# Making a seven-product pair of the first two up-projection blocks of each MLP in a two-layer decoder trunk

## The chip, the cores and the metric

The kernel runs on one core of one Trainium2 chip, in one launch. The time is device time in microseconds. Three runs of the kernel before took 1977.52, 1977.60 and 1978.59 us, median 1977.6 us. TensorE is called PE below, VectorE DVE, ScalarE ACT, GpSimd POOL and SyncE SP.

## What is computed

The input is one sequence of 256 tokens with 2048 features, in float32. Two layers are applied: x = x + differential attention, x = x + MLP, then a shared latent K/V, x = x + latent attention, x = x + MLP, and a last norm. The change touches only the two MLPs:

```
def sq_relu_mlp(h, w_up, w_down):
    return jnp.square(jax.nn.relu(h @ w_up)) @ w_down

x = x + sq_relu_mlp(rms_norm(x, mlp_norm_g[l]), w_up[l], w_down[l])      # l = 0, 1
```

w_up is 2048 x 8192 and w_down is 8192 x 2048, so each MLP reads 128 MB of weights, and each weight is used for only 256 tokens.

## The kernel before, in words

**Products.** A block is one product of the 256 tokens (two tiles of 128) with 2048 rows and 512 columns of weights. Activations and weights are each held as a high part (fp32r, written by ACT) and a low part (what is left, written by DVE), and PE makes three matmuls for each pair: high x high, high x low, low x high (lines 622 to 624). A block has eight halves of two 128-row chunks. A half is 2 chunks x 2 token tiles x 3 = 12 matmuls of 512 columns. PE is fed the activations as the weights that it loads, and the weight matrix as the moving operand.

**The flow of the weights.** SP loads a quad (512 rows x 512 columns, 1024 KB) into one of four slots of `raw`. ACT copies each half of it to `whi` (`split`), DVE subtracts to `wlo` (`split`), and PE waits for the low part (`lo_ready`) ahead of each half. `whi` and `wlo` hold four halves, so ACT's split of a half waits until PE has done the half four before. All four engines run orders written out by hand, and each executes its own order strictly. SP's order is the order of the quads, with the small moves between them.

**Seven products instead of eight.** Where two blocks of 512 columns form a pair, one quad of each (512 rows of the two blocks) is multiplied in a group of seven products instead of eight, from sums of parts (`seven`, FORMS). Every form has 2 chunks x 3 = 6 matmuls of 512 columns (lines 820 to 822), so a group has 42 where the plain halves have 48. DVE makes four sums of weights (`w_sum` and two in place in `raw`, lines 2218, 2221, 2228, 2232) and seven low parts (lines 2201, 2207), ACT seven high parts (lines 1401, 1405). The first thing that DVE's `seven` does is to wait for both quads of the group. The forms of the activations are made once for each MLP: four sums on DVE, `form_high` on ACT and `form_low` on DVE. Four of the forms go to shared banks (`side`), which ACT copies out (L1539) and DVE combines by four dependent sums (`combine`, L2175).

**One MLP.** The 8192 hidden columns are four quarters of four blocks. For each quarter there are up-projection blocks 0 to 3 and then four down-projection blocks. In the kernel before, up blocks 0 and 1 of quarter 0 are plain (`block_tok`). Blocks 2 and 3 are a pair, `up_pair(0, 1)`. In quarters 1 to 3 both `up_pair(q, 0)` and `up_pair(q, 1)` are pairs. In an `up_pair` the group stands after six halves of the first block, and six plain halves follow it. Its rows are those of quad 0 of the activations.

**After a block of a pair.** For the first block DVE adds the shared part to the bank `acc[1]` (`sum_first`, L2320), which releases that bank. ACT makes relu and square (`square_first`, L1460 and L1455), DVE turns the result (`up_turn`, L2304), SP moves it in four DMAs of 128 KB (`move_quads`, L459), and ACT and DVE then write its high and low part into `opB`. For the second block it is `sum_second` (L2328) and `square_second`. For the plain blocks of quarter 0 one ACT read of the bank does it (`drain_up`, L1447).

**The place of the moves in SP's order.** `move_quads(q, 0)` and `move_quads(q, 1)` stand in the list of `up_pair(q, 1)`: behind the fourth and the sixth quad, and for q = 0 the first of them behind the second quad. The fifth quad of that list is the one of slot 0, which the group of `up_pair(q, 1)` needs.

Of the kernel before, what the change touches and what calls it, by code (L numbers as in the profile page):

```python
# [28 lines left out]
F32 = mybir.dt.float32  # L29
# [3 lines left out]
ACT = mybir.ActivationFunctionType  # L33
# [59 lines left out]

def groups_of(l):

    made = [("out", l), ("up", l, 0, 1)]
    for q in range(QUARTERS - 1):
        made += [("first", l, q), ("down", l, q, 0), ("down", l, q, 1), ("up", l, q + 1, 0), ("up", l, q + 1, 1)]
    return made + [("first", l, QUARTERS - 1)]
# [49 lines left out]
def trunk(nc, x, positions, a_w_qkv, a_lambda, a_w_o, w_dkv, w_ukv, b_w_dq, b_w_uq, b_w_o, w_up, w_down,  # L149
# [11 lines left out]
    with ExitStack() as ctx:  # L161
# [218 lines left out]
        def _(sp):  # L380

            def quad(b, r, src, first=False, later=0):

                if not first:
                    sp.wait_ge(lo_ready, 8 * b + 2 * r - 6 + later)
                sp.dma_start(raw[:, r, 0:src.shape[1], 0:src.shape[2]], src).then_inc(raw_ready[r], 16)
# [62 lines left out]
            def mlp(l, v_in):  # L449
                def move_quads(q, j):  # L450

                    n = JB * (QUARTERS * l + q) + j
                    sp.wait_ge(sqT_done, n + 1)
                    if n:
                        sp.wait_ge(hid_lo, 2 * n)
                    if j == JB - 1:
                        sp.wait_ge(form_step, 4 * (FORM_SETS * l + 2 * q + 2) + 4)
                    for a in range(4):
                        sp.dma_start(quads_moved[:, :, a, :], quads[32 * a:32 * a + 32, :]).then_inc(sq_moves, 16)  # L459

                def first_down(q):

                    b = B_MLP[l] + 2 * JB * q + JB
                    for k, (j, r) in enumerate(DOWN_FIRST + ((0, 2), (1, 2)) + DOWN_LAST):
                        src = W_DOWN[l][:, KC * q + 4 * r:KC * q + 4 * r + 4, NB * j:NB * j + NB]
                        quad(b + k // 4, k % 4, src)
                        if k in (3, 5):
                            move_quads(q, JB - 2 + k // 4)

                def pair(q):  # L470

                    b = B_MLP[l] + 2 * JB * q + JB + 2
                    order = ((2, 0), (2, 1), (2, 2), (3, 2), (3, 0), (2, 3), (3, 3), (3, 1))
                    for i, (j, r) in enumerate(order):
                        src = W_DOWN[l][:, KC * q + 4 * r:KC * q + 4 * r + 4, NB * j:NB * j + NB]
                        quad(b + i // 4, i % 4, src, later=int(i in (0, 6)))

                def up_pair(q, i, after_pair=False):

                    b = B_MLP[l] + 2 * JB * q + 2 * i  # L480
                    order = ((0, 1), (0, 2), (0, 3), (0, 0), (1, 0), (1, 1), (1, 2), (1, 3))
                    for k, (j, r) in enumerate(order):
                        col = D * q + NB * (2 * i + j)
                        src = W_UP[l][:, 4 * r:4 * r + 4, col:col + NB]
                        quad(b + k // 4, k % 4, src, later=int(k == 7 or after_pair and k == 1))
                        if i and k in (1 if q == 0 else 3, 5):
                            move_quads(q, k // 4)

                for j in range(2):
                    for r in range(4):  # L490
                        quad(B_MLP[l] + j, r, W_UP[l][:, 4 * r:4 * r + 4, NB * j:NB * j + NB])
                        if (j, r) in ((0, 2), (1, 0)):
                            move_chunk(v_in + JB - 2 + j)
                up_pair(0, 1)
                for q in range(QUARTERS - 1):
                    first_down(q)
                    pair(q)
                    up_pair(q + 1, 0, after_pair=True)
                    up_pair(q + 1, 1)
                q = QUARTERS - 1  # L500
                first_down(q)
                for j in range(2, JB):
                    for r in range(4):
                        src = W_DOWN[l][:, KC * q + 4 * r:KC * q + 4 * r + 4, NB * j:NB * j + NB]
                        quad(B_MLP[l] + 2 * JB * q + JB + j, r, src, later=int(j == 2 and r == 0))
                        if l == 0 and j == 3 and r in (1, 3):
                            move_chunk(V_MLP0 + r // 2)
# [90 lines left out]
        def _(pe):  # L598
# [50 lines left out]
            def chunks_of(buf, c0, n=2):  # L649
                return [[buf[:, c0 + c, i, :] for i in range(2)] for c in range(n)]  # L650
# [220 lines left out]
            def mlp(l, v_in):  # L871
# [17 lines left out]
                def up_pair(q, i):  # L889

                    b = B_MLP[l] + 2 * JB * q + 2 * i
                    uses = [u[k] + U_QUARTER * q + i for k in range(2)]
                    for hf in range(6):
                        half_tok(b, hf, 1, chunks_of(opA, 4 + 2 * hf), first=hf == 0, uses=uses[1])
                    shares_free(SHARE["up", l, q, i])
                    pe.wait_ge(form_lo, FORM_SETS * l + 2)
                    seven(GROUP["up", l, q, i], b, 6, opA, 0, x_forms, uses[0], True, SHARED + ("B21", "T4"))
                    for hf in range(6):
                        half_tok(b + 1, hf + 2, 0, chunks_of(opA, 4 + 2 * hf), first=hf == 0, last=hf == 5, uses=uses[0],
                                 starts=(False, True))  # L900

                for j in range(2):
                    block_tok(B_MLP[l] + j, 1 - j, u[1 - j], opA, ready=None if j else opA_ready(v_in))
                up_pair(0, 1)
                def first_down(q):

# [192 lines left out]
        def _(act):  # L1099
# [40 lines left out]
            def used(b):  # L1140

                act.wait_ge(pe_halves, 8 * b + 8)
# [291 lines left out]
            def mlp(l, v_in, v_out, nxt, squares_from):  # L1434
# [5 lines left out]
                    fn(opB[:, 4 * j:4 * j + 4, 0, :].rearrange("p f (a n) -> p f a n", n=32), sqT,  # L1440
                       ACT.Copy).then_inc(hid_hi, 1)

                def drain_up(j):

                    s = 1 - j
                    used(B_MLP[l] + j)
                    fn(squares, turn_order(acc[s][:].rearrange("p t n -> p (t n)")), ACT.Relu).then_inc(drained[s], 2)  # L1447
                    act.wait_ge(drained[s], 2 * u[s] + 2)
                    square()

                def turn_order(sums):
                    return sums.rearrange("p (q r c) -> p q c r", c=4, r=32)

                def square():
                    fn(squares, squares, ACT.Square).then_inc(sq_done, 1)  # L1455
# [96 lines left out]
                body(B_MLP[l], {7: lambda: x_hi(v_in + JB - 1, G_MLP[l])})  # L1552
                drain_up(0)
                body(B_MLP[l] + 1, {3: lambda: form_high(x_forms[0], FORM_SETS * l + 1), 6: lambda: hid_high(0, 0)})
                drain_up(1)
                up_pair(0, 1, "plain")
                for q in range(QUARTERS - 1):
                    first_down(q)
                    pair(q)
# [194 lines left out]
        def _(dve):  # L1754
# [540 lines left out]
            def mlp(l, v_in, v_out, nxt):  # L2295
# [18 lines left out]
                def sum_first(q, i):  # L2314

                    dve.wait_ge(shared_sums, 4 * SHARE["up", l, q, i] + 3)
                    dve.wait_ge(sq_moves, 64 * (JB * (QUARTERS * l + q) + 2 * i))
# [32 lines left out]

                def x_form_sums():

                    tt_(act_whole, opA[:, 0:4, 0, :].bitcast(F32), opA[:, 0:4, 1, :].bitcast(F32),
                        ALU.add).then_inc(act_rebuilt, 1)
                    dve.wait_ge(act_rebuilt, 2 * l + 2)
                    form_sums(act_whole.rearrange("p f (a n) -> p f a n", n=32), FORM_SETS * l + 1)
# [66 lines left out]
                def up_pair(q, i, follows):  # L2423
# [25 lines left out]
                    for hf in range(3):  # L2449
                        split(b + 2, hf)  # L2450

                body(B_MLP[l], {7: lambda: x_lo(v_in + JB - 1, G_MLP[l]), 8: lambda: stream_stats(2 * l + 1, True),
                                9: x_form_sums})
                body(B_MLP[l] + 1, {3: lambda: up_turn(0, 0), 4: lambda: form_low(x_forms, FORM_SETS * l + 1), 6: lambda: hid_low(0, 0)})
                up_pair(0, 1, "plain")
                for q in range(QUARTERS - 1):
                    sum_second(q, 1)
                    first_down(q)
# [258 lines left out]
```

## Time and profile before

| | |
|---|---|
| median of three runs | 1977.6 us |
| profiled execution, own time | 1977.89 us |
| span of its profile | 1975.9 us |
| PE busy | 1966.4 us, 9068 matmuls |
| DVE busy | 1679.9 us |
| ACT busy | 1229.9 us |
| mean DMA rate | 212 GB/s |

A busy share is an average over the whole span, and the ends of matmuls are modelled, so a PE row of 0.39 us overlaps the next. The distance between the starts of two matmuls is what one costs. The stretch that the change touches is the first 90 us of each MLP. The first MLP starts on PE at 378.99 us, the second 912.08 us later.

### The profile page before, as it was taken

Reading aid. Unit: us, or ns where it says so; the run is one execution under the profiler, and the core shown is the slowest. Engines: PE = TensorE matmul, PEld = TensorE weight load, DVE = VectorE, ACT = ScalarE, POOL = GpSimd, SP = SyncE. Lnnn points to the kernel's source line nnn. Section 1 sums busy time; section 2 is a strip of 40 time slices with the busy share of each in tenths; the row PEclk is TensorE's granted clock in tenths of the full one; section 3 lists DMA queues with packets and bytes.
Section 4 is the critical chain, followed back from the end, with each engine's and each line's share of the span. In section 5 each row is a group of like instructions: output and inputs, shape, how many; then the busy total and the mean of one; then the engine's idle time right before and its main releaser. Section 6 shows DMA issues by size and latency. Waiting matters only on the chain.

```text
span 1975.9 us, 24462 instructions
## 1 busy us (share of the span) xinstructions
PE 1966.4 (100%) x9068; PEld 1639.2 (83%) x9068; DVE 1679.9 (85%) x2053; ACT 1229.9 (62%) x1579; POOL 34.3 (2%) x45
## 2 busy tenths in 40 slices
PE   9999999999999999999999999999999999999998
PEld 7888888888888888888888998888888888888887
DVE  7789997878988998898886787977998898898886
ACT  6555555656667566656656665656566666666663
POOL 0000000000000000000000000000000000000000
PEclk9999999999999999999999999999999999999999
DMA  8655546766787587677666554676587678658663
GB/s 304 217 171 184 178 169 198 232 203 215 224 242 232 190 242 241 211 232 225 224 219 208 147 152 138 224 237 224 188 230 239 226 226 240 210 204 256 216 233 117
DMA packets 269406, 418.23 MB, mean 212 GB/s; under 512 B 18801, under 2 KB 88817, under 8 KB 269297
## 3 DMA queue, kind: packets, MB, share of 16 engines
q1 hardware_dynamic: 262800, 401.06, 62.2%
q0 software_dynamic: 3456, 12.58, 3.5%
q10 hardware_dynamic: 3040, 3.15, 0.5%
q8 instruction: 66, 1.08, 0.2%
q14 instruction: 44, 0.35, 0.0%
HBM read 379.00 MB, written 2.10 MB: 193 GB/s over the span
## 4 chain that ended last, share of the span: by engine, by line
PE 97%; issue 2%; DVE 0%; ACT 0%; POOL 0%; POOLq 0%; DVEq 0%; ACTq 0%
PE acc L622 23%; PE acc L624 23%; PE acc L623 23%; PE side L821 3%; PE side L822 3%; PE side L820 3%; PE acc L820 3%; PE acc L822 3%; PE acc L821 2%; PE acc L642 2%; PE acc L643 2%; PE acc L644 2%; PE acc L980 1%; PE acc L982 1%; PE acc L981 1%
## 5 line engine op out<-in xcount | busy, mean ns | idle before, releaser
L1127 ACT ACTIVATE whi<-raw 128x1024 fp32r<-128x1024 f32 x556 | 570.1, 1045 | 319.6 <-PE acc L624 251.7
L1774 DVE TENSOR_TENSOR wlo<-raw,whi 128x1024 fp32r<-128x1024 f32 x556 | 659.1, 1204 | 108.8 <-ACT whi L1127 107.2
L622 PE MATMUL acc<-whi,opA 128*128 128x512 f32 (+2 forms) x1072 | 414.8, 387 | 0.0
L624 PE MATMUL acc<-whi,opA 128*128 128x512 f32 (+2 forms) x1072 | 414.0, 386 | 0.0
L623 PE MATMUL acc<-wlo,opA 128*128 128x512 f32 (+2 forms) x1072 | 413.8, 386 | 0.0
L622 PE MATMUL acc<-whi,opB 128*128 128x512 f32 x944 | 368.7, 391 | 0.0
L624 PE MATMUL acc<-whi,opB 128*128 128x512 f32 x944 | 367.6, 389 | 0.0
L623 PE MATMUL acc<-wlo,opB 128*128 128x512 f32 x944 | 367.3, 389 | 0.0
L624 PEld LDWEIGHTS acc<-whi,opA 128*128 128x128 f32 x1072 | 201.3, 188 | 40.3
L622 PEld LDWEIGHTS acc<-whi,opA 128*128 128x128 f32 x1072 | 201.3, 188 | 40.1 <-issue 0.3
L623 PEld LDWEIGHTS acc<-wlo,opA 128*128 128x128 f32 x1072 | 201.4, 188 | 40.0
L624 PEld LDWEIGHTS acc<-whi,opB 128*128 128x128 f32 x944 | 177.2, 188 | 37.1
L622 PEld LDWEIGHTS acc<-whi,opB 128*128 128x128 f32 x944 | 177.2, 188 | 36.7 <-DVE wlo L1774 0.3
L623 PEld LDWEIGHTS acc<-wlo,opB 128*128 128x128 f32 x944 | 177.2, 188 | 36.5
L1405 ACT ACTIVATE whi<-raw 128x1024 fp32r<-128x1024 f32 x108 | 114.3, 1058 | 104.2 <-PE acc L624 60.2
L1401 ACT ACTIVATE extra_hi<-raw 128x1024 fp32r<-128x1024 f32 x72 | 75.7, 1052 | 120.6 <-PE side L822 120.6
L2207 DVE TENSOR_TENSOR wlo<-raw,whi 128x1024 fp32r<-128x1024 f32 x108 | 131.6, 1218 | 0.0
L2201 DVE TENSOR_TENSOR extra_lo<-raw,extra_hi 128x1024 fp32r<-128x1024 f32 x72 | 87.9, 1221 | 16.6 <-ACT extra_hi L1401 16.4
L2304 DVE STREAM_TRANSPOSE o_sb<-junk 128x1024 f32<-128x1024 f32 x32 | 39.8, 1243 | 44.9 <-ACT junk L1455 44.9
L642 PE MATMUL acc<-whi,opA 128*128 128x512 f32 x184 | 72.0, 391 | 0.3 <-DVE wlo L1774 0.2
L643 PE MATMUL acc<-wlo,opA 128*128 128x512 f32 x184 | 71.7, 389 | 0.0
L644 PE MATMUL acc<-whi,opA 128*128 128x512 f32 x184 | 71.6, 389 | 0.0
(385 smaller groups left out, 2824.6 us busy)
## 6 DMA issues: line engine op xcount, KB each, us to landing
raw<-in_w_up SPq DMA_DIRECT2D x128, 1024.0 KB, 6.0
raw<-in_w_down SPq DMA_DIRECT2D x128, 1024.0 KB, 5.1
raw<-in_a_w_qkv SPq DMA_DIRECT2D x44, 1024.0 KB, 5.1
prob<-o_sb SPq DMA_DIRECT2D x168, 128.0 KB, 2.6
raw<-in_a_w_o SPq DMA_DIRECT2D x16, 1024.0 KB, 5.1
raw<-in_b_w_o SPq DMA_DIRECT2D x16, 1024.0 KB, 5.1
raw<-in_w_ukv SPq DMA_DIRECT2D x32, 256.0 KB, 4.1
xs<-junk POOLq DMA_DIRECT2D x12, 512.0 KB, 5.5
```

The lines of the kernel that those rows point to most:

```text
L622: mm(o, a_hi, w_hi, start=start, stop=False)
L623: mm(o, a_hi, w_lo, start=False, stop=False)
L624: done = mm(o, a_lo, w_hi, start=False, stop=last and c == chunks - 1)
L642: mm(o, a_hi, whi[:, place, :], start=start, stop=False)
L643: mm(o, a_hi, wlo[:, place, :], start=False, stop=False)
L644: done = mm(o, a_lo, whi[:, place, :], start=False, stop=end)
L820: mm(o, a_hi, hi[:, place + c, :], start=first and c == 0, stop=False)
L822: done = mm(o, a_lo, hi[:, place + c, :], start=False, stop=last and c == 1)
L1127: done = fn(whi[:, place:place + ch, 0:n], raw[:, r, c0:c0 + ch, 0:n], ACT.Copy)
L1405: fn(whi[:, 2 * (hf % 4):2 * (hf % 4) + 2, :], source[f], ACT.Copy).then_inc(hi_ready, 1)
L1774: done = tt_(wlo[:, place:place + ch, 0:n], raw[:, r, c0:c0 + ch, 0:n], whi[:, place:place + ch, 0:n].bitcast(F32), ALU.subtract)
L2207: tt_(wlo[:, places, :], src, whi[:, places, :].bitcast(F32), ALU.subtract).then_inc(lo_ready, 1)
```

## The change

The first two up blocks of each MLP become `up_first`, a pair of its own. PE makes six halves of block 0, four halves of block 1, then the group of seven on quad 3, then the last two halves of block 1. The activations' forms are now made from quad 3 (chunks 12 to 15) and not quad 0, so every `up_pair` takes quad 3 for its group too and the other quads in rising order. `drain_up` is gone. ACT copies the shared parts behind the high part of the next block's first half; on DVE the low parts of the last half of the pair and of the next block's first half stand ahead of `combine` and `sum_first`. `up_pair(0, 1)` now follows a pair ("up"), so it holds `sum_second`, `square_second` and the writing of block 0's result to `opB`. In SP's list the first moves of quarter 0 now stand behind the fourth quad.

```diff
-    made = [("out", l), ("up", l, 0, 1)]
+    made = [("out", l), ("up", l, 0, 0), ("up", l, 0, 1)]
...
# SP
-                    order = ((0, 1), (0, 2), (0, 3), (0, 0), (1, 0), (1, 1), (1, 2), (1, 3))
+                    order = ((0, 0), (0, 1), (0, 2), (0, 3), (1, 3), (1, 0), (1, 1), (1, 2))
...
-                        if i and k in (1 if q == 0 else 3, 5):
+                        if i and k in (3, 5):
                             move_quads(q, k // 4)
...
-                up_pair(0, 1)
+                for k, (j, r) in enumerate(((0, 0), (0, 1), (0, 2), (1, 0), (1, 1), (0, 3), (1, 3), (1, 2))):
+                    quad(B_MLP[l] + k // 4, k % 4, W_UP[l][:, 4 * r:4 * r + 4, NB * j:NB * j + NB])
+                    if k in (2, 4):
+                        move_chunk(v_in + JB - 2 + k // 4)
+                up_pair(0, 1, after_pair=True)
...
# PE
-                for j in range(2):
-                    block_tok(B_MLP[l] + j, 1 - j, u[1 - j], opA, ready=None if j else opA_ready(v_in))
+                def up_first():
+                    b, ready = B_MLP[l], opA_ready(v_in)
+                    for hf in range(6):
+                        ready(hf)
+                        half_tok(b, hf, 1, chunks_of(opA, 2 * hf), first=hf == 0, uses=u[1])
+                    for hf in range(4):
+                        half_tok(b + (hf + 6) // 8, (hf + 6) % 8, 0, chunks_of(opA, 2 * hf), first=hf == 0, uses=u[0])
+                    ready(6)
+                    ready(7)
+                    shares_free(SHARE["up", l, 0, 0])
+                    pe.wait_ge(form_lo, FORM_SETS * l + 2)
+                    seven(GROUP["up", l, 0, 0], b + 1, 2, opA, 12, x_forms, None, True, SHARED + ("B21", "T4"))
+                    for hf in (6, 7):
+                        half_tok(b + 1, hf, 0, chunks_of(opA, 2 * hf - 4), last=hf == 7)
...
# ACT
-                drain_up(0)
-                body(B_MLP[l] + 1, {3: lambda: form_high(x_forms[0], FORM_SETS * l + 1), 6: lambda: hid_high(0, 0)})
-                drain_up(1)
-                up_pair(0, 1, "plain")
+                    split(b + 1, 0)
+                    form_high(x_forms[0], FORM_SETS * l + 1)
+                    split(b + 1, 1)
+                    seven(GROUP["up", l, 0, 0], b + 1, 2, (1, b + 1), (2, b + 1), {})
+                    split(b + 1, 6)
+                    split(b + 1, 7)
+                    split(b + 2, 0)
+                    act.wait_ge(pe_halves, 8 * b + 14)
+                    for k in range(4):
+                        fn(up_shared[k], side[k], ACT.Copy).then_inc(shared_copied, 1)
+                    split(b + 2, 1)
+                    square_first(0, 0)
+                    split(b + 2, 2)
+                up_pair(0, 1, "up")
...
# DVE
+                    stream_stats(2 * l + 1, True)
+                    x_form_sums()
+                    split(b + 1, 0)
+                    form_low(x_forms, FORM_SETS * l + 1)
+                    seven(GROUP["up", l, 0, 0], b + 1, 2, (1, b + 1), (2, b + 1), 8 * b + 8,
+                          {"first sum": lambda: split(b + 1, 1)})
+                    split(b + 1, 6)
+                    split(b + 1, 7)
+                    split(b + 2, 0)
+                    combine(SHARE["up", l, 0, 0], up_shared)
+                    sum_first(0, 0)
+                    split(b + 2, 1)
+                    up_turn(0, 0)
+                    split(b + 2, 2)
+                up_pair(0, 1, "up")
```

## Rows read from the trace of the kernel before

**Rows 1.** The page: busy times, granted clock in 40 slices, chain that ended last.
```profile
PE 1966.4 (100%) x9068; PEld 1639.2 (83%) x9068; DVE 1679.9 (85%) x2053; ACT 1229.9 (62%) x1579; POOL 34.3 (2%) x45
...
PEclk9999999999999999999999999999999999999999
...
PE 97%; issue 2%; DVE 0%; ACT 0%; POOL 0%; POOLq 0%; DVEq 0%; ACTq 0%
```

**Rows 2.** Waits of PE, first and last of three: total us, times, longest us.
```profile
PE side L675 <- DVE junk L1929: 1.1, 1, 1.1
...
PE acc L642 <- DVE wlo L1774: 0.2, 1, 0.2
```

**Rows 3.** PE's timeline, first MLP: start us, length us, instruction.
```profile
378.99 0.39 PE L622 MATMUL acc<-whi,opA 128*128 128x512 f32 x1
...
391.46 0.39 PE L623 MATMUL acc<-wlo,opA 128*128 128x512 f32 x1
...
441.63 0.40 PE L820 MATMUL acc<-whi,opA 128*128 128x512 f32 x1
...
448.57 0.39 PE L622 MATMUL acc<-whi,opA 128*128 128x512 f32 x1
```

**Rows 4.** DVE's timeline, first up block; last row: the same in the second MLP.
```profile
392.36 1.67 DVE L1822 SCALAR_TENSOR_TENSOR opA<-prob,gains_x,opA 128x256 fp32r<-128x256 f32 x4
...
395.09 0.15 DVE L1828 TENSOR_REDUCE xms<-xss 128x2 f32<-128x8 f32 x1
...
397.80 1.22 DVE L2353 TENSOR_TENSOR attn_both<-opA 128x1024 f32<-128x1024 f32 x1
...
400.53 1.22 DVE L1774 TENSOR_TENSOR wlo<-raw,whi 128x1024 fp32r<-128x1024 f32 x1
...
1309.88 1.22 DVE L2353 TENSOR_TENSOR attn_both<-opA 128x1024 f32<-128x1024 f32 x1
```

**Rows 5.** ACT's timeline after the group of up_pair(0, 1); in brackets idle and releaser.
```profile
448.83 1.06 ACT L1127 ACTIVATE whi<-raw 128x1024 fp32r<-128x1024 f32 x1 [1.14 <-PE acc L822]
449.80 0.58 ACT L1539 ACTIVATE junk<-side 128x512 f32<-128x512 f32 x1
...
457.11 2.06 ACT L1460 ACTIVATE junk<-o_sb 128x1024 f32<-128x1024 f32 x1 [1.77 <-DVE o_sb L2320]
459.20 1.06 ACT L1455 ACTIVATE junk<-junk 128x1024 f32<-128x1024 f32 x1
```

**Rows 6.** DVE's timeline there.
```profile
451.87 0.69 DVE L2175 TENSOR_TENSOR junk<-junk 128x512 f32<-128x512 f32 x1 [0.72 <-ACT prob L1539]
...
454.66 1.22 DVE L1774 TENSOR_TENSOR wlo<-raw,whi 128x1024 fp32r<-128x1024 f32 x1
455.80 1.22 DVE L2320 TENSOR_TENSOR o_sb<-acc,junk 128x1024 f32<-128x1024 f32 x1
...
460.29 1.25 DVE L2304 STREAM_TRANSPOSE o_sb<-junk 128x1024 f32<-128x1024 f32 x1 [2.15 <-ACT junk L1455]
```

**Rows 7.** SP's timeline in up_pair(1, 1): the moves and the quads behind them.
```profile
587.59 2.60 SPq L459 DMA_DIRECT2D prob<-o_sb  x4
590.25 3.69 SPq L386 DMA_DIRECT2D raw<-in_w_up  x2
```

**Rows 8.** DVE's timeline there: turn, first sum of the group, low parts.
```profile
586.32 1.25 DVE L2304 STREAM_TRANSPOSE o_sb<-junk 128x1024 f32<-128x1024 f32 x1 [2.15 <-ACT junk L1455]
...
596.58 1.23 DVE L2218 TENSOR_TENSOR attn_both<-raw 128x1024 f32<-128x1024 f32 x1 [3.04 <-issue]
...
598.89 1.18 DVE L1774 TENSOR_TENSOR wlo<-raw,whi 128x1024 fp32r<-128x1024 f32 x1
...
602.26 1.22 DVE L1774 TENSOR_TENSOR wlo<-raw,whi 128x1024 fp32r<-128x1024 f32 x1
```

**Rows 9.** Waits of DVE's first group sum: total us, times, longest.
```profile
DVE attn_both L2218 <- issue: 17.2, 6, 3.2
```

**Rows 10.** Quads issued from 355 to 470 us, from issue to landing.
```profile
DMA to landing us min/median/max: 5.0/5.5/9.3
```

More of the change, by code:

```diff
@@ L485, in up_pair @@
                         quad(b + k // 4, k % 4, src, later=int(k == 7 or after_pair and k == 1))
-                        if i and k in (1 if q == 0 else 3, 5):
+                        if i and k in (3, 5):
                             move_quads(q, k // 4)
-                for j in range(2):
[L490 to L493, printed above, removed]
-                up_pair(0, 1)
+                for k, (j, r) in enumerate(((0, 0), (0, 1), (0, 2), (1, 0), (1, 1), (0, 3), (1, 3), (1, 2))):
[3 more added lines that the diff above has]
+                up_pair(0, 1, after_pair=True)
                 for q in range(QUARTERS - 1):
@@ L893, in up_pair @@
                     for hf in range(6):
-                        half_tok(b, hf, 1, chunks_of(opA, 4 + 2 * hf), first=hf == 0, uses=uses[1])
+                        half_tok(b, hf, 1, chunks_of(opA, 2 * hf), first=hf == 0, uses=uses[1])
                     shares_free(SHARE["up", l, q, i])
                     pe.wait_ge(form_lo, FORM_SETS * l + 2)
-                    seven(GROUP["up", l, q, i], b, 6, opA, 0, x_forms, uses[0], True, SHARED + ("B21", "T4"))
+                    seven(GROUP["up", l, q, i], b, 6, opA, 12, x_forms, uses[0], True, SHARED + ("B21", "T4"))
                     for hf in range(6):
-                        half_tok(b + 1, hf + 2, 0, chunks_of(opA, 4 + 2 * hf), first=hf == 0, last=hf == 5, uses=uses[0],
+                        half_tok(b + 1, hf + 2, 0, chunks_of(opA, 2 * hf), first=hf == 0, last=hf == 5, uses=uses[0],
                                  starts=(False, True))
-                for j in range(2):
-                    block_tok(B_MLP[l] + j, 1 - j, u[1 - j], opA, ready=None if j else opA_ready(v_in))
+                def up_first():
[12 more added lines that the diff above has]
+                        half_tok(b + 1, hf, 0, chunks_of(opA, 2 * hf - 4), last=hf == 7)
+                up_first()
                 up_pair(0, 1)
@@ L1441, in hid_high @@
                        ACT.Copy).then_inc(hid_hi, 1)
[L1443 to L1449, printed above, removed]
                 def turn_order(sums):
@@ L1550, in last_gains, with up_first @@
                     act.dma_start(g_high, final_norm_g[D // 2:D].partition_broadcast(P)).then_inc(g_high_in, 16)
-                body(B_MLP[l], {7: lambda: x_hi(v_in + JB - 1, G_MLP[l])})
-                drain_up(0)
-                body(B_MLP[l] + 1, {3: lambda: form_high(x_forms[0], FORM_SETS * l + 1), 6: lambda: hid_high(0, 0)})
-                drain_up(1)
-                up_pair(0, 1, "plain")
+                def up_first():
+                    b = B_MLP[l]
+                    for hf in range(3, 8):
+                        split(b, hf)
+                    x_hi(v_in + JB - 1, G_MLP[l])
+                    split(b + 1, 0)
[11 more added lines that the diff above has]
+                    split(b + 2, 2)
+                up_first()
+                up_pair(0, 1, "up")
                 for q in range(QUARTERS - 1):
@@ L2316, in sum_first @@
                     dve.wait_ge(shared_sums, 4 * SHARE["up", l, q, i] + 3)
-                    dve.wait_ge(sq_moves, 64 * (JB * (QUARTERS * l + q) + 2 * i))
+                    if l or q or i:
+                        dve.wait_ge(sq_moves, 64 * (JB * (QUARTERS * l + q) + 2 * i))
                     if q and i == 0:
@@ L2351, in x_form_sums @@
                 def x_form_sums():
-                    tt_(act_whole, opA[:, 0:4, 0, :].bitcast(F32), opA[:, 0:4, 1, :].bitcast(F32),
+                    tt_(act_whole, opA[:, 12:16, 0, :].bitcast(F32), opA[:, 12:16, 1, :].bitcast(F32),
                         ALU.add).then_inc(act_rebuilt, 1)
@@ L2450, in up_pair, with up_first @@
                         split(b + 2, hf)
[L2452 to L2455, printed above, removed]
+                def up_first():
+                    b = B_MLP[l]
+                    for hf in range(3, 8):
+                        split(b, hf)
+                    x_lo(v_in + JB - 1, G_MLP[l])
+                    stream_stats(2 * l + 1, True)
[12 more added lines that the diff above has]
+                    split(b + 2, 2)
+                up_first()
+                up_pair(0, 1, "up")
                 for q in range(QUARTERS - 1):
```

## The prediction, made before the changed kernel was run

> **What bounds the kernel now.** I read the page first. PE is busy for 1966.4 of 1975.9 us, the chain that ended last is 97% PE, and the granted clock stands in the top tenth in all 40 slices [rows 1]. Next the waits of PE: three in the whole kernel, the longest 1.1 us, the shortest 0.2, none at a line of an MLP's products [rows 2]. So nothing but PE's own products costs time now. A product less is worth its spacing, and every wait that the change gives PE adds in full. Then the timelines of PE, ACT, DVE and SP, to see how far ahead of PE the other engines run.
>
> **The products (a gain).** A plain product costs (391.46 - 378.99) / 55 = 0.2267 us, a half of twelve 2.72 us. In a group 30 products take 448.57 - 441.63 = 6.94 us, 0.2313 us each, so a group of 42 takes 9.71 us where the eight rows of products before, 48 plain ones, took 10.88 [rows 3]. The gain is 1.17 us for each MLP, 2.3 us for both. The bounds are 1.17 and 1.36 (were the six products simply left out). I take 1.17, since it was measured in a group. PE would then show 9056 products.
>
> **The front of the new pair (nothing, barely).** The group stands ten halves behind the start of the MLP, 27.2 us, and its forms come from the chunks that arrive last. I laid DVE's new order end to end from 392.36, where the low parts of the last activations begin: 1.6 us for them and 0.6 for the statistics (the row of 395.09 and its two followers), then 2.73 for the form sums (397.80 to 400.53) [rows 4]. That gives 397.3. Behind it stand, one every 1.14 us (454.66 to 455.80 [rows 6]): low part of half 8, form_low, first sum, low part of half 9, second sum, B22, T1, third sum, B21, fourth sum, B11. So B11, the eleventh, starts at 397.3 + 11.4 = 408.7 and ends at 409.9. PE wants it at 378.99 + 27.2 + 3 x 1.39 = 410.35. That leaves 0.4 us, with the load ahead of the product (below) 0.2; T1 and B21 before it have more, and each form behind it gains 0.25. ACT's high parts are due one place ahead and its list is shorter, so DVE sets this. I put the front at nothing. If each hand-over between engines costs more than I allow, it costs a few tenths for each MLP; the upper bound is 1.0, the lower 0, since PE can't run ahead of its own products.
>
> **The back of the new pair (the loss).** Here the order matters. Two plain halves follow the group, where six follow it in every up_pair. But the whole treatment of block 0 hangs on the end of the group's last form, T4. From the end of T4, by rows of the same work behind the group of up_pair(0, 1):
>
> - ACT is released: 448.83 - 448.57 = 0.26 [rows 3, 5]. In the new order the copies come right then.
> - four copies until DVE's combine starts: 451.87 - 449.80 = 2.07 [rows 5, 6]
> - combine: 454.66 - 451.87 = 2.79 [rows 6]
> - sum_first until relu starts: 457.11 - 455.80 = 1.31 [rows 5, 6]
> - relu 459.20 - 457.11 = 2.09; square until the turn starts 460.29 - 459.20 = 1.09 [rows 5, 6]
>
> The turn of block 0 so starts 9.61 us behind the end of T4. In SP's order the first moves now stand ahead of the fifth quad of up_pair(0, 1), and DVE's group in that pair waits for this quad before anything else. The same order stands in quarters 1 to 3, which gives its prices:
>
> - turn to moves: 587.59 - 586.32 = 1.27; moves to the quad: 590.25 - 587.59 = 2.66 [rows 7, 8]
> - quad to DVE's first sum: 596.58 - 590.25 = 6.33 [rows 7, 8]. That DVE waited for just this quad shows in "3.04 <-issue", six times in the kernel, once for each such pair [rows 8, 9].
> - first sum, a turn and a low part: the low part of half 4 of the block is written at 598.89 + 1.18, 3.49 behind the first sum [rows 8]
>
> Sum: 9.61 + 1.27 + 2.66 + 6.33 + 3.49 = 23.36 us from the end of T4 until half 4 of the next block can be multiplied. I add 0.2 for the load ahead of the first product (no row shows it bare; bounds 0 and 0.3). PE gets there after six halves, 6 x 2.72 = 16.32. So PE stands still for 7.2 us in this stretch. Some 1.1 us of that already falls on the first half of the pair, because its bank acc[1] is freed only by sum_first (0.26 + 2.07 + 2.79 + 1.22 = 6.3 behind T4, wanted at 5.44), and the larger rest, near 6, falls ahead of half 4. Half 5 is late again. DVE needs a low part of block 0's result, the second sum and the low part, 602.26 - 598.89 = 3.37 [rows 8], where a half lasts 2.72: 0.7 more. Behind it the pair is like all others. B22's low part then follows 1.14 behind half 5's, where PE takes 2.72 for that half, and the low parts of the forms that follow are 1.14 or 2.28 apart against 1.39 on PE: I count no further wait, with some tenths of margin only.
>
> What hides behind this: DVE's and ACT's other added work (three low parts, four sums, combine, two more adds; three high parts, four copies, longer relus) is on the path only where listed. The group rows of quad 3 in the other up_pairs change no count, slot or wait: nothing. SP's quads for the new pair stand in the same slots and places as before; the two of the group are issued near 387 (two quads behind the moves that end there) and DVE wants them at 399.6; the slowest landing in the stretch is 9.3 [rows 10], so they are hidden. DVE is what waits for the late quad; queued behind it are the turn of block 1 and the low parts of halves 4 and 5, and PE waits for these. SP's own queue behind the moves holds this quad and the next; both only run late together.
>
> **The sum.** For each MLP 7.2 + 0.7 - 1.17 = 6.8 us more, for two 13.6. The second MLP's ACT, DVE and SP rows stand as the first's do, 912.08 us later (1309.88 - 397.80 [rows 4]), so I count it alike. The profiled execution took 1977.89 us, 2.0 over its span: 1991.5. It lies 0.3 over the median shown, so a median would be 1991.2. Bounds: the quad's landing is the unsure term. It took 6.33 here and from 5.0 to 9.3 over the stretch [rows 10], but the far ends belong to quads alone in the queue and to the second of two issued together. From 5.4 to 7.4 is what I allow for a quad behind moves, with the next issued 0.5 us behind it: -1.9 to +2.1 for both MLPs, and the front's 0 to 1 each. The likeliest case runs from 1989 to 1995.
>
> **Rivals.**
> - *A. The wait is covered* (not slower). In quarters 1 to 3 the same order of moves and quad makes DVE wait for 3 us and PE for nothing [rows 2, 9]. For it: the code of SP is the same. Against it: there the turn starts 4.6 us ahead of the end of the pair (T4 to turn 460.29 - 448.57 = 11.7, T4 to the end 16.3), here 9.61 - 5.44 = 4.2 us behind it, 8.8 later. PE wants half 4 there at 586.32 + 4.6 + 4 x 2.72 = 601.8 and the low part is written at 600.07 [rows 8], so its margin, less the load, is 1.5 us. It decides at that: a turn up to 1.5 us later costs nothing, and I find 8.8 (8.8 - 1.5 = 7.3, the 7.2 of above by another way). If it held, only the products would count: 1977.9 - 2.3 = 1975.5.
> - *B. Part of the wait.* If the hand-overs behind T4 are shorter in the new order or DVE has slack that I don't see, so that half of the 15.8 us of waits stays away: 1977.9 + 7.9 - 2.3 = 1983.5. For it: the durations are taken from another place in the order. Against it: each step of the chain waits for the one before, and no row of them varies by more than some hundredths (the turn that waited 2.15 us for the square in rows 6 waited 2.15 again in rows 8).
> - *C. The clock falls in the long wait.* PE's standstill of about 6 us ahead of half 4 has no like in the trace: the longest wait is 1.1 us, and the granted clock never left its upper level [rows 1, 2]. If PE comes back at 1.2 instead of 2.4 GHz, the twelve products of half 4 take 5.44 instead of 2.72 us, of which 0.7 would have been waited anyway: 2.0 more for each MLP, 1991.5 + 4.0 = 1995.5. If two halves ran so, 2.7 more each time, it would be near 2001. For it: the wait is five times the longest one so far. Against it: no row.
>
> The Trainium skill, "TensorE: Matmul & The Clock Gate", Part 1, says that the array's clock is halved once the engine has been idle and is given back only after it has been busy again. By that rule case C would be the rule and not the exception. No run here shows it.
>
> **How the numbers follow.** The likeliest case (both waits, upper clock) 0.64; C 0.18; B 0.09; A 0.08; the gain somewhere larger than the products 0.01. The time is 1991.3. From 1986 to 1997 it holds the first case, most of C and the upper part of B. A measurement of this kernel tells about 0.2% from no change, 4 us. A is within 0.2%, B mostly slower: faster 0.02, same 0.09, slower 0.89.
>
> **What would show it.** In the trace of the changed kernel, for each MLP: PE waiting for a low part of plain splits (L1774's successor) once for about 6 us and once for 0.7, ahead of halves 4 and 5 of the third up block; about 1 us ahead of that block's first half, released by DVE's sum_first; DVE's first group sum of up_pair(0, 1) idle for about 5 us with the quad's landing behind it, and so eight such waits where there were six; a quad issued just behind four moves near 429 us. The front is right if no wait of PE for an extra low part exceeds a few tenths. Wrong it would be if PE shows no wait over 2 us, if the quad of slot 0 is issued ahead of the moves, or if PE waits for the forms at the group's start. Case C shows in the granted clock of the 5 us behind the wait.

## The result and the profile after

The changed kernel takes 1994.55 us (median of six runs, 1994.08 to 1995.76), the kernel before 1978.36 us in the runs beside it (six, 1977.52 to 1978.74). The ratio is 1.0084, with a 95% interval of 1.0073 to 1.0094: slower by 16 us. The forecast was slower, 1991.3 us, range 1986 to 1997. The profiled execution took 1995.6 us over a span of 1993.8.

The first view is the page of the changed kernel: busy times, and the chain that ended last. Against [rows 1], PE has 12 products fewer, DVE and ACT have more work, and PE's share of the chain is 94% where it was 97%.

```profile
PE 1969.7 (99%) x9056; PEld 1640.4 (82%) x9056; DVE 1704.6 (85%) x2081; ACT 1243.7 (62%) x1595; POOL 34.4 (2%) x45
...
PE 94%; issue 3%; DVE 1%; ACT 1%; SPq 0%; POOL 0%; POOLq 0%; DVEq 0%; ACTq 0%
```

PE's busy time rose from 1966.4 to 1969.7 us although it has fewer products. Something made products longer. The waits of PE in the changed kernel (total us, times, longest us) answer to [rows 2]:

```profile
PE acc L621 <- DVE wlo L1797: 13.0, 2, 6.6
PE acc L621 <- DVE o_sb L2344: 1.7, 2, 0.8
PE side L674 <- DVE junk L1952: 1.1, 1, 1.1
```

The first two are new, and each comes once in each MLP. The first is for a low part, the second for the bank that `sum_first` (L2344) frees. PE's timeline shows where the first MLP stands still (start us, length us, instruction, in brackets idle and releaser):

```profile
422.54 0.47 PE L621 MATMUL acc<-whi,opA 128*128 128x512 f32 x1 [0.84 <-DVE o_sb L2344]
...
433.45 0.39 PE L623 MATMUL acc<-whi,opA 128*128 128x512 f32 x1
440.32 0.80 PE L621 MATMUL acc<-whi,opA 128*128 128x512 f32 x1 [6.48 <-DVE wlo L1797]
440.91 0.63 PE L622 MATMUL acc<-wlo,opA 128*128 128x512 f32 x1
...
443.05 0.61 PE L621 MATMUL acc<-whi,opA 128*128 128x512 f32 x1
443.47 0.42 PE L622 MATMUL acc<-wlo,opA 128*128 128x512 f32 x1
443.73 0.40 PE L623 MATMUL acc<-whi,opA 128*128 128x512 f32 x1
```

422.54 is the first product of `up_pair(0, 1)`, 440.32 the first of its half 4. Six products from 440.91 to 443.47 are 0.43 us apart, where [rows 3] has 0.2267. The granted clock (columns: stretch, its length, PE busy, PEclk, DMA share, GB/s) shows why:

```profile
430.00:435.00 5.00, 3.84 (x17) 1.00 0.95 266
435.00:440.00 5.00, 0.00 (x0) 0.67 0.51 199
440.00:445.00 5.00, 4.68 (x14) 0.65 0.33 82
445.00:450.00 5.00, 5.00 (x24) 1.00 0.79 235
...
440.00:442.00 2.00, 1.68 (x4) 0.50 0.04 8
```

A granted clock of 1.00 is 2.4 GHz, 0.50 is 1.2 GHz, and what lies between is a stretch with both. The clock fell while PE stood still, and rose again after seven products at 1.2 GHz, at 443.5. What follows is DVE's and SP's side of the same wait, first DVE and then SP (answering to [rows 8] and [rows 7]):

```profile
425.68 1.25 DVE L2327 STREAM_TRANSPOSE o_sb<-junk 128x1024 f32<-128x1024 f32 x1 [2.15 <-ACT junk L1461]
...
436.78 1.23 DVE L2241 TENSOR_TENSOR attn_both<-raw 128x1024 f32<-128x1024 f32 x1 [6.42 <-issue]
...
439.08 1.18 DVE L1797 TENSOR_TENSOR wlo<-raw,whi 128x1024 fp32r<-128x1024 f32 x1
```

```profile
426.95 2.62 SPq L459 DMA_DIRECT2D prob<-o_sb  x4
429.62 1.21 SPq L386 DMA_DIRECT2D raw<-in_w_up  x2
```

The two quads behind the moves took 7.1 and 8.9 us from issue to landing. The second of these views is of two quads of the kernel before that stand as close together behind four moves, issued at 386.74 and 387.46:

```profile
L386 SPq DMA_DIRECT2D raw<-in_w_up x2: 441/532/622, 429.6 to 430.4; - x2
DMA to landing us min/median/max: 7.1/8.0/8.9
```

```profile
L386 SPq DMA_DIRECT2D raw<-in_w_up x2: 513/569/625, 386.7 to 387.5; - x2
DMA to landing us min/median/max: 7.4/8.4/9.3
```

DVE's waits for the first sum of a group were six in the kernel before [rows 9]. Now they are eight, as the prediction said:

```profile
DVE attn_both L2241 <- issue: 31.2, 8, 6.5
```

In order: turn at 425.68, moves at 426.95, quad at 429.62, landing 7.1 us later, DVE's first sum at 436.78, low part of half 4 written at 440.26, first product of half 4 at 440.32.

**Where the 17.9 us of the span went.** PE's timeline gives the stretch from the first product of the MLP's up blocks to its first down product.

| stretch | before | after | difference |
|---|---|---|---|
| first MLP, up blocks of quarter 0 | 85.91 | 94.31 | +8.40 |
| from there to the second MLP | 826.17 | 826.19 | 0 |
| second MLP, up blocks of quarter 0 | 85.90 | 94.86 | +8.96 |

These two stretches hold 17.4 us; the rest, 0.5, lies ahead of the first and behind the second. In the first I added up what the distances between products exceed the ordinary one by: 1.08 at the start of `up_pair(0, 1)`, 0.09 at half 2, 6.64 ahead of half 4, and 1.6 for the slow products behind it, 9.42 in all. 9.42 less the gain of the products is 8.40, so the gain is 1.0 us. In the second MLP it is 9.97 - 8.96 = 1.0; there the slow products cost 2.1.

### The profile page after: what moved, and what is told of

It reads as the page before. It is cut to its first block, busy times and chain, and to the rows that moved or that the text cites. A ratio compares the mean times of both kernels' runs of the same rounds, so it can differ in the third digit from the quotient of the medians.

```text
span 1993.8 us, 24498 instructions
## 1 busy us (share of the span) xinstructions
PE 1969.7 (99%) x9056; PEld 1640.4 (82%) x9056; DVE 1704.6 (85%) x2081; ACT 1243.7 (62%) x1595; POOL 34.4 (2%) x45
## 3 DMA queue, kind: packets, MB, share of 16 engines
q1 hardware_dynamic: 262800, 401.06, 61.4%
q8 instruction: 66, 1.08, 0.2%
## 4 chain that ended last, share of the span: by engine, by line
PE 94%; issue 3%; DVE 1%; ACT 1%; SPq 0%; POOL 0%; POOLq 0%; DVEq 0%; ACTq 0%
PE acc L621 22%; PE acc L623 22%; PE acc L622 22%; PE side L820 4%; PE side L821 4%; PE side L819 4%; PE acc L819 3%; PE acc L821 3%; PE acc L820 3%; PE acc L641 2%; PE acc L642 2%; PE acc L643 2%; PE acc L994 1%; PE acc L995 1%; PE acc L996 1%
## 5 line engine op out<-in xcount | busy, mean ns | idle before, releaser
L1141 ACT ACTIVATE whi<-raw 128x1024 fp32r<-128x1024 f32 (+2 forms) x548 | 561.6, 1044 | 299.7 <-PE acc L623 230.8
L1797 DVE TENSOR_TENSOR wlo<-raw,whi 128x1024 fp32r<-128x1024 f32 (+2 forms) x548 | 648.6, 1203 | 89.7 <-ACT whi L1141 88.2
L621 PE MATMUL acc<-whi,opA 128*128 128x512 f32 (+2 forms) x1040 | 404.5, 389 | 14.7 <-DVE wlo L1797 13.0
L623 PE MATMUL acc<-whi,opA 128*128 128x512 f32 (+2 forms) x1040 | 402.8, 387 | 0.0
L622 PE MATMUL acc<-wlo,opA 128*128 128x512 f32 (+2 forms) x1040 | 402.6, 387 | 0.0
L621 PEld LDWEIGHTS acc<-whi,opA 128*128 128x128 f32 x1040 | 196.3, 189 | 55.6 <-DVE wlo L1797 14.4
L623 PEld LDWEIGHTS acc<-whi,opA 128*128 128x128 f32 x1040 | 196.0, 189 | 39.6
L622 PEld LDWEIGHTS acc<-wlo,opA 128*128 128x128 f32 x1040 | 196.3, 189 | 38.7
L1419 ACT ACTIVATE whi<-raw 128x1024 fp32r<-128x1024 f32 x114 | 120.6, 1058 | 120.7 <-DVE raw L2251 62.1
L2230 DVE TENSOR_TENSOR wlo<-raw,whi 128x1024 fp32r<-128x1024 f32 x114 | 138.8, 1217 | 0.0
L2241 DVE TENSOR_TENSOR attn_both<-raw 128x1024 f32<-128x1024 f32 x38 | 46.3, 1217 | 31.2 <-issue 31.2
L641 PE MATMUL acc<-whi,opA 128*128 128x512 f32 x184 | 72.0, 391 | 0.3 <-DVE wlo L1797 0.2
```

What stands on the lines that cost most here:

```text
L621: mm(o, a_hi, w_hi, start=start, stop=False)
L622: mm(o, a_hi, w_lo, start=False, stop=False)
L623: done = mm(o, a_lo, w_hi, start=False, stop=last and c == chunks - 1)
L641: mm(o, a_hi, whi[:, place, :], start=start, stop=False)
L1141: done = fn(whi[:, place:place + ch, 0:n], raw[:, r, c0:c0 + ch, 0:n], ACT.Copy)
L1419: fn(whi[:, 2 * (hf % 4):2 * (hf % 4) + 2, :], source[f], ACT.Copy).then_inc(hi_ready, 1)
```

## The experiments

The theory: the chain from the end of T4 over the copies, combine, the squares, the turn and the moves to the quad holds DVE, and DVE holds PE; the fall of the clock adds to it. The main rival: DVE's added work in this stretch is too much wherever the quad stands.

**quad_first.** One line of SP's order: the moves stand behind the fifth quad.

```diff
-                        if i and k in (3, 5):
-                            move_quads(q, k // 4)
+                        if i and k in (4 if q == 0 else 3, 5):
+                            move_quads(q, k // 5)
```

> Only SP's order is changed against the changed kernel: in quarter 0 the fifth quad of up_pair(0, 1), the one that DVE's group waits for, is issued ahead of the first four moves, not behind them. Theory (the quad is late because it stands behind the moves of block 0's turned result, and DVE waits for it with all low parts queued behind): the quad is issued near 424 us instead of 429.6, DVE's first sum of that group starts near 430.4 instead of 436.8, and the next thing late is the landing of the moves, which the turn of block 1 needs: low part of half 4 near 436.5. PE's long wait falls from 6.5 to about 2.7 us, the clock stays at its upper level, and half 5 waits 0.7. Per MLP 3.8 less wait, 1.6 less slow products, 0.7 more wait: about 4.7, so 1994.5 - 9.4 = 1985. Rival (DVE simply has too much added work in this stretch, some 12 us for each MLP, wherever the quad stands): the wait moves to other low parts and the time stays within 2 us of 1994.5.

Measured: 1981.49 us (ten runs, 1980.72 to 1982.46), ratio to the kernel before 1.0017 (1.0008 to 1.0027), 13 us less than the changed kernel. The up stretches take 87.60 us each, 1.7 more than in the kernel before: 2.66 us of distances too long (1.1 for the bank, 0.8 ahead of half 4, 0.6 ahead of half 5, 0.1 at half 2), less the products' 1.0. The waits of PE in quad_first:

```profile
PE acc L621 <- DVE wlo L1797: 1.9, 4, 0.6
PE acc L621 <- DVE o_sb L2344: 1.7, 2, 0.8
```

DVE's timeline in quad_first shows its first sum of the group without a wait for the quad, and the turn of block 1 waiting only for ACT's square:

```profile
429.64 1.22 DVE L2241 TENSOR_TENSOR attn_both<-raw 128x1024 f32<-128x1024 f32 x1
431.33 1.25 DVE L2327 STREAM_TRANSPOSE o_sb<-junk 128x1024 f32<-128x1024 f32 x1 [0.46 <-ACT junk L1461]
```

The rival falls: with the same work on DVE most of the loss is gone. I had expected 1985, since I took the landing of the moves for the next thing late. It wasn't: the last of them landed at 430.9, and the turn of block 1 waited for ACT's square until 431.3. The clock never left its upper level.

**moves_early.** The moves stand behind the second quad, as in the kernel before.

```diff
-                        if i and k in (3, 5):
+                        if i and k in (1 if q == 0 else 3, 5):
```

> Only SP's order is changed: in quarter 0 the first moves stand behind the second quad of up_pair(0, 1), as in the kernel before, so that three quads (slots 2, 3 and 0) stand behind them. Theory (SP's queue order behind the late turn sets the wait): three quads are issued within 1.5 us behind the moves near 429.6 and land one after another, the last of them 1 to 4 us later than the one quad does now: PE's long wait grows from 6.5 to between 7.5 and 10.5, 1994.5 + 2 to 8, near 1998. Rival (DVE's load sets the wait): no change, 1994.5.

Measured: 2005.99 us (four runs, 2004.48 to 2007.02), 11 us more than the changed kernel. The direction is that of the theory, the size beyond its range (I had expected at most 8 us more). The first row is PE's wait, the second DVE's first group sum:

```profile
446.51 0.79 PE L621 MATMUL acc<-whi,opA 128*128 128x512 f32 x1 [11.64 <-DVE wlo L1797]
```

```profile
442.97 1.23 DVE L2241 TENSOR_TENSOR attn_both<-raw 128x1024 f32<-128x1024 f32 x1 [11.55 <-issue]
```

The four quads behind the moves were issued within 1.9 us and landed after 6.8 to 13.1 us. The third of them is the one that DVE waits for: DVE's wait ended at 442.97, some 11 us after its issue near 432. I had allowed for three quads that share the rate and 4 us at most; a fourth was issued with them, and PE's wait grew by 5.2 us, where 4 was the end of my range.

**lows_behind.** One part of the change undone, the place of the two low parts ahead of `combine`: combine first, then the two low parts.

```diff
                     split(b + 1, 6)
-                    split(b + 1, 7)
-                    split(b + 2, 0)
                     combine(SHARE["up", l, 0, 0], up_shared)
                     sum_first(0, 0)
+                    split(b + 1, 7)
+                    split(b + 2, 0)
                     split(b + 2, 1)
```

> Only DVE's order in the new pair is changed: combine and sum_first stand ahead of the low parts of the pair's last half and of the next block's first half, not behind them. Theory (the end is set by the chain from T4 over the turn, the moves and the quad, not by where PE waits before it): combine can't start earlier, since it waits for ACT's copies, so the chain is the same; PE waits about 5 us ahead of the pair's last half and 3 ahead of half 4 of the next block instead of 0.9 and 6.5. The sum is the same, 8 us for each MLP; the clock may stay up, so 1992.5 to 1995. Rival (the low parts' place ahead of combine is worth what they were moved for): PE's 5 us are lost on top, 1994.5 + 10 = 2004.

Measured: 1994.11 us (four runs, 1992.03 to 1994.22), level with the changed kernel. PE waits in other places, and the end is the same:

```profile
PE acc L621 <- DVE wlo L1797: 10.9, 4, 4.6
```

```profile
424.17 0.79 PE L621 MATMUL acc<-whi,opA 128*128 128x512 f32 x1 [4.61 <-DVE wlo L1797]
```

The clock fell in this kernel too, in the wait of 4.6 us (granted clock 0.51 from 425 to 430 us), which I had thought might be short enough. In the first MLP the stretch took 92.72 us, 1.6 less than in the changed kernel, in the second 94.36, 0.5 less. The slow products now lie ahead of half 4, where PE would have waited anyway. In the first MLP half 4 starts 60.9 us behind the MLP's first product (61.2 in the changed kernel), and at full clock. In the second the four moves took 3.4 us of SP instead of 2.6, half 4 starts 62.0 us behind it and half 5 waited 0.6, so less is left of the saving. The rival's 2004 is far off: the place of the two low parts is worth next to nothing as long as the chain behind T4 sets when half 4 can start.

**dummy_products and dummy_again.** PE multiplies something else while it waits.

```diff
                     for hf in range(6):
+                        if q == 0 and hf == 4:
+                            pe.wait_ge(shared_copied, 4 * SHARE["up", l, 0, 1])
+                            for _ in range(25):
+                                mm(side[2], opA[:, 0, 0, 0:P], opA[:, 0, :, :].rearrange("p i t -> p (i t)"), start=True, stop=True)
                         half_tok(b, hf, 1, chunks_of(opA, 2 * hf), first=hf == 0, uses=uses[1])
```

> The changed kernel, with 25 products of opA with itself put into a free side bank ahead of half 4 of up_pair(0, 1) in both MLPs, so that PE is busy for 25 x 0.227 = 5.7 us of the 6.5 us in which it stood still. Their result is not used. Theory (the fall of the clock after the standstill costs time): the granted clock stays at its upper level, half 4 takes 2.72 instead of 4.4 us, half 5 then waits 0.7: 0.95 us less for each MLP, 1992.6. Rival (the slow products are hidden, since the next low parts are late anyway): 1994.5 with the clock up. If the dummy products themselves delay half 4, it would be above 1994.5.

> dummy_products once more with more rounds, beside the changed kernel. The profile of its first run shows the expected 1.0 us less for each MLP; the medians, taken in different calls, differed by 0.6 only. Theory (the clock's fall costs about 0.9 us for each MLP net): 1.5 to 2 us below after_again. Rival (the clock costs nothing net): within 0.5.

> The changed kernel once more, beside the next one on the same chip: 1994.5 again.

Measured first: 1993.91 us (four runs, 1992.24 to 1994.34), where I had expected 1992.6. This is 0.6 below the changed kernel, measured at another time, which the spread of the runs can't tell from nothing. Then beside each other: changed kernel 1995.08 us (five runs, 1994.52 to 1996.5), with dummy products 1993.01 (five, 1991.64 to 1993.83), 2.1 us less, at the end of the expected 1.5 to 2. The up stretches of the first trace with dummy products take 93.53 and 93.59 us against 94.31 and 94.86 in the changed kernel: 0.8 and 1.3 less. Those of the second take 93.20 and 93.63 us where the changed kernel beside it took 94.87 and 95.44: 1.7 and 1.8 less. The spread lies in the changed kernel, whose slow products cost 1.6 and 2.1 us in its first trace and 2.4 and 2.5 in its second; with the clock up, 0.6 of that comes back as the wait ahead of half 5. The dummy products don't delay half 4: it starts 60.8 to 61.3 us behind the MLP's first product with them and 60.9 to 61.4 without. In the kernel with dummy products the granted clock stays at its upper level:

```profile
435.00:440.00 5.00, 4.98 (x22) 1.00 0.60 228
440.00:445.00 5.00, 3.81 (x15) 1.00 0.25 61
```

So of the 16 us some 2 are the clock's: 2.1 by the medians beside each other, 2.0 and 3.5 by the two pairs of traces (the profiled run of the changed kernel in the second pair was the slowest of its five). The rest is the waits themselves, less the gain of the products.

**splits_ahead.** quad_first, and ACT and DVE make the parts of halves 2 to 5 first. On DVE (ACT's order is changed in the same way):

```diff
                     split(b + 2, 1)
+                    split(b + 2, 2)
                     up_turn(0, 0)
-                    split(b + 2, 2)
...
                     split(b, 3)
+                    if q == 0:
+                        split(b, 4)
                     def after_first():
                         up_turn(q, 2 * i - 1)
-                        split(b, 4)
-                        if follows == "up":
-                            hid_low(q, 2 * i - 2)
+                        if q:
+                            split(b, 4)
+                            if follows == "up":
+                                hid_low(q, 2 * i - 2)
...
+                    def after_second():
+                        split(b, 5)
+                        if q == 0:
+                            hid_low(0, 0)
```

> quad_first, and in the first quarter ACT and DVE make the high and low parts of halves 2 to 5 of up_pair(0, 1) ahead of the squares, turns and the writing of block 0's result, not behind them. Theory (after quad_first PE waits for DVE's order: 1.0 us for the bank that sum_first frees, then 0.7 and 0.5 ahead of halves 4 and 5, whose low parts stand behind a turn that waits for ACT): the waits ahead of halves 4 and 5 go, the 1.0 us for the bank stays, up to 0.5 moves into the group, since DVE has no idle time left there. Per MLP 0.7 to 1.2 less than quad_first, about 1979.5. Rival (DVE's work is the bound in this stretch): the same waits come back within the group, no change against quad_first, 1981.5.

Measured: 1979.35 us (eleven runs, 1978.65 to 1979.97), ratio 1.0006 (0.9997 to 1.0015). This is what was expected, and the rival, 1981.5, falls. The up stretches take 86.51 and 86.22 us, 1.1 and 1.4 less than in quad_first. The waits ahead of halves 4 and 5 are gone, and 0.46 us has come back ahead of the group's B11 in the first MLP.

**bank_sooner and bank_again.** splits_ahead, and `sum_first` between the third and the fourth sum of `combine`.

```diff
                     tt_(o, a, b, op).then_inc(shared_sums, 1)
+                    if k == 2 and after_third:
+                        after_third()
...
-                    combine(SHARE["up", l, 0, 0], up_shared)
-                    sum_first(0, 0)
+                    combine(SHARE["up", l, 0, 0], up_shared, lambda: sum_first(0, 0))
```

> splits_ahead, and in the new pair sum_first stands between the third and the fourth sum of combine, which it doesn't need. Theory: acc[1] is free 0.6 us earlier, so the wait of 1.0 us at the first half of up_pair(0, 1) falls to 0.4; of these 0.6 us up to 0.3 comes back in the group, where DVE has no margin. 0.3 to 0.6 less for each MLP, 1978.5 to 1979, level with the kernel before. Rival (DVE is the bound there): all of it comes back, 1979.5 like splits_ahead.

> bank_sooner once more, beside the kernel before and low_on_pool: its first stretch of each MLP takes 85.8 to 86.1 us, its time is within 0.6 us of the kernel before.

Measured: 1978.37 us (eleven runs, 1977.39 to 1980.4) where the kernel before took 1977.8, ratio 1.0003 (0.9994 to 1.0012); again 1978.35, ratio 1.0002 (0.9993 to 1.0011). The up stretches take 86.09 and 85.78 us, then 86.02 and 85.81, where the kernel before took 85.91 and 85.90. This is the kernel before's time within the measurement: the gain of the products is there (1.0 us for each MLP), and as much is waited (1.3 us in the first, 0.9 in the second). The waits of PE that remain in the MLPs of bank_sooner:

```profile
PE acc L621 <- DVE o_sb L2352: 0.6, 2, 0.3
PE side L819 <- DVE extra_lo L2232: 0.3, 1, 0.3
```

**low_on_pool.** bank_sooner, and GpSimd makes the low part of block 0's result.

```diff
             def mlp_shared(l):
+                pool.wait_ge(hid_hi, JB * QUARTERS * l + 1)
+                high, low = (opB[:, 0:4, i, :].rearrange("p f (a n) -> p f a n", n=32) for i in range(2))
+                nc.gpsimd.tensor_tensor(low, sqT, high.bitcast(F32), ALU.subtract).then_inc(hid_lo, 2)
...
                         split(b, 5)
-                        if q == 0:
-                            hid_low(0, 0)
```

> bank_sooner, and the low part of block 0's result (one 128 x 1024 subtraction in each MLP) is made by GpSimd, which is idle there, and not by DVE. Theory (what is left of the waits in bank_sooner, 0.6 us ahead of the group's form B11, is DVE's load alone): DVE is 1.14 us ahead in the group, that wait goes, and the first stretch of each MLP takes 85.3 to 85.5 us where it took 85.8 to 86.1 in bank_sooner and 85.9 in the kernel before: 1977.0 to 1977.5. Rival: GpSimd takes several us for it, so the second moves and the quad behind them in SP's order start later and the wait comes back in the second half of the pair, or DVE is slowed beside it: 1978.4 or more.

Measured: 1980.55 us (eleven runs, 1979.28 to 1981.06), 2.2 more than bank_again beside it. The rival's second half is right. DVE and GpSimd in the first MLP:

```profile
432.49 3.11 DVE L2255 TENSOR_TENSOR raw<-raw 128x1024 f32<-128x1024 f32 x1
435.52 1.21 DVE L1806 TENSOR_TENSOR wlo<-raw,whi 128x1024 fp32r<-128x1024 f32 x1
```

```profile
432.11 2.41 POOL L580 TENSOR_TENSOR opB<-prob,opB 128x1024 fp32r<-128x1024 f32 x1 [127.58 <-ACT opB L1457]
```

DVE's second sum took 3.11 us instead of 1.22, and it ended 1.1 us after GpSimd's instruction. In the second MLP the two started together, DVE's sum took its ordinary 1.18 us and GpSimd's instruction 3.50; DVE's next one, a low part, took 3.44 and again ended 1.1 us after GpSimd's. DVE lost 1.9 and 2.2 us to save 1.14, and PE waited 1.4 ahead of half 5 (up stretches 86.91 and 86.83 us). The Trainium skill, "SBUF — State Buffer", "SBUF: two separate sides", says that a DVE instruction with two SBUF inputs and a GpSimd instruction that reads SBUF lock each other out for the whole length of the one that started first. By that rule DVE's instruction runs its own 1.2 us only once GpSimd's has ended, and the trace agrees: 1.1 us from the one end to the other in both MLPs. So whether DVE's load is all that is left of the waits in bank_sooner wasn't shown by this run; the wait ahead of B11 did go when half 5 came late, but that may be due to the delay of PE.

## Why the prediction was right, and where it missed

The forecast of slower holds, and so does its mechanism. Its time is 3.3 us low. By its steps:

- **The products.** Counted right (9056). Forecast gain 1.17 us for each MLP, measured 1.0 to 1.1 in the up stretches of the changed kernel and of quad_first.
- **The front.** Forecast at nothing, with a margin of 0.2 us. No product ahead of the pair's end was late: right.
- **The chain behind T4.** Forecast 9.61 us from T4's end to the turn. T4 ended at 416.09 where the next plain product starts in the changed kernel, the turn at 425.68: 9.6. Turn to moves 1.27, moves to quad 2.67: as forecast. The bank's 1.1 us ahead of the pair: measured 1.0 to 1.1.
- **The quad's landing.** This is the first mis-sized term. I took 6.33 us from a quad behind moves with the next one issued 3.3 us later. Here the next was issued 0.8 behind it, and the quad landed in 7.1. I had named this as the unsure term, with 7.4 at its end. The trace before held a closer row than the one I took: the two quads issued 0.7 us apart at 386.74 and 387.46, also behind four moves, landed after 7.4 and 9.3. The runs fit this: 6.8 to 7.3 us where the next quad came 0.7 to 1.0 us behind, 6.3 where it came 1.9 behind (lows_behind), 5.6 and 6.1 with nothing close behind (quad_first). That the quads issued close together slow each other is argued from these rows; no run changed this distance alone. It costs 0.8 us for each MLP.
- **The wait at half 5.** Forecast 0.7 us; it didn't appear, since PE's half 4 ran slowly. In quad_first and with dummy products, at full clock, it was there with 0.6.
- **The clock.** This is the term that I left out of the likeliest case and gave 0.18, as case C, with 2.0 us for each MLP. It fell in both MLPs of the changed kernel. Kept up by the dummy products, it gave back 0.8 to 1.8 us for each MLP. So the chance was too low, and the price somewhat too high. I had said that by the rule of the Trainium skill ("TensorE: Matmul & The Clock Gate", Part 1) this would be the normal case, and then weighed it down because no row showed a long wait. That a trace without long waits shows no fall is no evidence against one. The trace now agrees with the page: 0.50 behind a standstill of 6.5 us, 1.00 again after seven products.

The sum closes: 7.9 us of waits as forecast, 0.8 more for the landing, 0.7 less at half 5 and 1.6 more for the slow products of the first MLP make 9.6, where the stretch shows 9.4; less the 1.0 of the products that is 8.4 instead of 6.8. So the range held the time with two misses of the same sign, a landing taken too short and a clock taken to stay up, and one small one against them.

Case A (the wait is covered) was ruled out by the turn's place, 8.8 us later than in the other quarters. quad_first confirms the reason: with the quad issued ahead of the moves, the turn at its late place costs DVE no wait for it.

## What to carry to other kernels

Where an engine that is the bottleneck never waits, a change that shortens its work by 1 us has to be followed to everything that hangs on the end of the moved step. Here the products of the group moved four halves nearer to the end of the pair, 10.9 us, and a queue's order (a transfer behind moves that wait for a result) turned this into 6.5 us of standstill. Ask of every queue that a late result is moved through what stands behind it and who waits for that; one line in SP's order was worth 13 us of 16. And where the forecast holds a standstill of the matrix engine that is longer than any in the trace, count the fall of its clock as part of it.

## What the runs showed of the hardware

- PE's clock fell to 1.2 GHz in standstills of 6.5, 11.6 and 4.6 us and stayed at 2.4 GHz over those of 1.4 us and less (lows_behind, low_on_pool). It came back while PE multiplied at 1.2 GHz, after 7 to 14 products 0.43 us apart. 25 useless products in the gap of 6.5 us kept it up, which gave back 0.8 to 1.8 us.
- Four quads of 1024 KB issued within 1.9 us landed after 6.8 to 13.1 us, one with a second 0.7 to 1.0 us behind it after 6.8 to 7.3, one with nothing close behind it after 5.6 and 6.1 (quad_first).
- A sum and a subtraction of DVE with two SBUF operands took 3.1 and 3.4 us instead of 1.2 beside a GpSimd subtraction of the same shape, which took 2.4 and 3.5.
